# Gates' products spread over the heads of differential attention, with their sigmoid finished on DVE

## The chip, the cores and the metric

The kernel runs on one core of a Trainium2 chip. The metric is the device time of one execution in microseconds (us), as the median of several runs. TensorE multiplies and turns tiles, ACT (ScalarE) copies and does exponentials, DVE (VectorE) does elementwise work, POOL (GpSimd) does small elementwise work and issues stores, SP (SyncE) issues loads. The engines run their own programs in order and meet in semaphores.

## The reference

One layer of an encoder on 512 tokens of width 1024, all in float32. After an RMS norm one projection gives q, k, v of differential attention (8 heads), the latents of a second attention (MLA), and two gates of 1024 columns each:

```python
z = h @ w_in[l]
z_qa, z_ka, z_va, z_cq, z_ckv, z_kr, z_g = jnp.split(z, IN_OFFSETS, axis=-1)
o_a = diff_attention(q_a, k_a, v_a, lam, lam_init, g_subln[l])
o_b = mla_attention(z_cq, z_ckv, z_kr, positions, g_q[l], g_kv[l], w_uq[l], w_ukv[l])
gates = jax.nn.sigmoid(z_g + b_gates[l]).reshape(b, s, 2, d)
merged = gates[:, :, 0] * (o_a @ w_o_diff[l]) + gates[:, :, 1] * (o_b @ w_o_mla[l])
x = x + merged @ w_out[l]
x = x + moe_ffn(rms_norm(x, g_ffn[l]), ...)
```

Differential attention computes two softmax maps a head and applies their weighted difference to v. The mixture of experts (top 4 of 32) follows and takes the larger part of the time; the change does not touch it.

## The kernel before

Every float32 product is made of three products of halves: a tile is split into hi (ACT copies it to the fp32r type) and lo (DVE or POOL subtracts), and TensorE adds hi*hi, hi*lo and lo*hi. Weights stream in chunks of 128x2048 values (1 MB) through a ring of four raw tiles; `act_split` and `dve_split` make whi and wlo (two of each). `GROUPS` lists the projections as groups of two chunks: 4 rotary groups (q, k), 2 value groups, 3 latent groups, 4 gate groups (w_in's last 2048 columns), then 7 groups that need the latents. The list sets the order on every engine. A group fills four PSUM banks, the next one the other four; ACT evacuates them, for a gate group with a sigmoid and bias, and POOL stores the result to DRAM (`gT_scratch` for the gates).

Then come the two attentions, q, k and v of a head being loaded again from DRAM by SP. In differential attention a head has four units of 128 queries. For a unit TensorE makes both score tiles (`pe_scores`, banks 0 to 3 by turns), DVE takes the maxima (`dve_top`), ACT the exponentials (`act_exp`) and the scaled second map (`act_term`), DVE combines the two (`dve_combine`), TensorE turns the map (`pe_turn`, banks 4 and 5 by turns), ACT and DVE evacuate it as aT_hi and aT_lo (`act_map`, `dve_map`), and TensorE applies it to v for two units at a time (`pe_values`, bank 6) for the head before. `pe_squares` sums the squares of a finished head in one-column matmuls (bank 7). `act_next` splits q and k of the next head, and in the last head those of head 0 of latent attention. All four engines' programs are written out by `one_da(h, ...)`, for the middle heads as a hardware loop.

In the output stage (`dve_output`) four groups of two chunks (21.8 us of TensorE each, w_o_mla and w_o_diff for each half of the columns) are multiplied by their gates, loaded back into the one tile gstage, summed into mtmp and split into mT_hi and mT_lo; two groups of w_out tiles take these. A group's banks come free (`oset_free`) with its product by the gate.

## Time and profile before

| | us |
|---|---|
| median of 3 runs (1993.59 to 2000.27) | 1996.61 |
| the profiled execution: time | 1999.97 |
| its span | 1998.1 |
| projections, up to the last projection matmul | 426.8 |
| differential attention | 428.9 to 545.0 |
| TensorE busy in the span | 1862.7 |
| DVE, ACT busy in the span | 1444.1, 1196.0 |

The span is from the first to the last instruction of the profiled execution, whose own time is 1.9 us longer. Shares of busy time are averages over stages; the stage tells what is waited for.

### The profile page before, as it was taken

What the parts mean: (1) busy time and instruction counts of PE and PEld (TensorE: products, weight loads), DVE (VectorE), ACT (ScalarE), POOL (GpSimd) and SP (SyncE); (2) the same over time, 40 slices, a digit from 0 to 9 for tenths busy, and PEclk for the clock granted to TensorE, in tenths of its full rate; (3) what the DMA queues carried; (4) which work ended last, traced back from release to release, by engine and by line L of the source; (5) the groups of instructions that cost most, each with busy time, mean ns of one, the idle gap of its engine ahead of it and who ended that gap; (6) DMA issues with size and microseconds to landing.
All of it is one profiled execution on the core that took longest, in us unless ns stands there. A gap on an engine that the chain in (4) does not pass through costs nothing.

```text
span 1998.1 us, 25763 instructions
## 1 busy us (share of the span) xinstructions
PE 1862.7 (93%) x8871; PEld 1537.4 (77%) x8871; DVE 1444.1 (72%) x1121; ACT 1196.0 (60%) x1046; POOL 259.3 (13%) x253
## 2 busy tenths in 40 slices
PE   5999998988887999789999999999999999999993
PEld 4888886766676788668888888888888888888882
DVE  4221312338878644779999999999999999999992
ACT  3332423348855322457777777777777776777772
POOL 0000000012244100421121111101001010100101
PEclk9999998988888999789999999999999999999997
DMA  5333343631222344479999999999999999999993
GB/s 194 127 127 131 106 147 75 204 132 53 69 63 69 142 174 175 160 274 401 389 392 385 395 387 391 390 385 387 381 389 374 392 380 382 384 379 388 375 357 116
DMA packets 184418, 530.67 MB, mean 266 GB/s; under 512 B 21761, under 2 KB 45860, under 8 KB 184374
## 3 DMA queue, kind: packets, MB, share of 16 engines
q1 hardware_dynamic: 169494, 485.13, 64.3%
q0 software_dynamic: 14880, 44.95, 8.1%
q8 instruction: 29, 0.48, 0.1%
q14 instruction: 15, 0.12, 0.0%
HBM read 495.84 MB, written 42.63 MB: 269 GB/s over the span
## 4 chain that ended last, share of the span: by engine, by line
PE 53%; DMA 1%; ACT 1%; issue 1%; DVE 1%; POOL 0%; POOLq 0%; ACTq 0%; DVEq 0%
PE ps L1838 33%; PE ps L1841 17%; PE ps L1824 1%; PE ps L1816 1%; DMA raw<-in_w_down 1%; PE ps L1863 0%; ACT mwhi L1367 0%; DMA y_scratch<-ye,sidx 0%; ACT whi L1367 0%; DVE x L1631 0%; DMA x<-y_scratch 0%; DMA lists<-table_scratch 0%; ACT ye L1392 0%; DVE mwlo L1528 0%; POOL stat L1736 0%
## 5 line engine op out<-in xcount | busy, mean ns | idle before, releaser
L1528 DVE TENSOR_TENSOR wlo<-raw,whi 128x2048 fp32r<-128x2048 f32 x128 | 293.1, 2290 | 23.5 <-ACT whi L1367 22.9
L1528 DVE TENSOR_TENSOR mwlo<-mraw,mwhi 128x2048 fp32r<-128x2048 f32 x128 | 290.2, 2288 | 26.9 <-ACT mwhi L1367 25.0
L429 DVE TENSOR_TENSOR wlo<-raw,whi 128x2048 fp32r<-128x2048 f32 (+2 forms) x46 | 100.5, 2187 | 276.9 <-ACT whi L423 276.4
L1528 DVE TENSOR_TENSOR mwlo<-raw,mwhi 128x2048 fp32r<-128x2048 f32 x128 | 287.3, 2286 | 8.1 <-ACT mwhi L1367 6.3
L1367 ACT ACTIVATE mwhi<-mraw 128x2048 fp32r<-128x2048 f32 x128 | 242.9, 1913 | 80.2 <-DMA mraw<-in_w_down 39.4
L1367 ACT ACTIVATE whi<-raw 128x2048 fp32r<-128x2048 f32 x128 | 245.4, 1918 | 53.2 <-DMA raw<-in_w_down 27.7
L1367 ACT ACTIVATE mwhi<-raw 128x2048 fp32r<-128x2048 f32 x128 | 242.5, 1914 | 20.3 <-PE ps L1841 6.5
L1838 PE MATMUL ps<-mwhi,xT_hi 128*128 128x512 f32 x760 | 239.1, 396 | 7.6 <-DVE mwlo L1528 7.4
L423 ACT ACTIVATE whi<-raw 128x2048 fp32r<-128x2048 f32 (+2 forms) x46 | 84.1, 1833 | 260.2 <-PE ps L470 147.0
L1838 PE MATMUL ps<-mwlo,xT_hi 128*128 128x512 f32 x760 | 235.2, 391 | 0.0
L1841 PE MATMUL ps<-mwhi,xT_lo 128*128 128x512 f32 x760 | 235.2, 391 | 0.0
L1838 PEld LDWEIGHTS ps<-mwhi,xT_hi 128*128 128x128 f32 x760 | 140.9, 189 | 42.7 <-DVE mwlo L1528 12.4
L1838 PEld LDWEIGHTS ps<-mwlo,xT_hi 128*128 128x128 f32 x760 | 143.4, 189 | 30.4
L1841 PEld LDWEIGHTS ps<-mwhi,xT_lo 128*128 128x128 f32 x760 | 143.2, 188 | 30.2
L468 PE MATMUL ps<-whi,hT_hi 128*128 128x512 f32 (+1 forms) x288 | 110.7, 384 | 3.2 <-DVEq L2105 3.2
L470 PE MATMUL ps<-whi,hT_lo 128*128 128x512 f32 (+1 forms) x288 | 110.2, 383 | 0.0
L469 PE MATMUL ps<-wlo,hT_hi 128*128 128x512 f32 (+1 forms) x288 | 110.1, 382 | 0.0
L1379 ACT ACTIVATE xT_hi<-ps 128x1024 fp32r<-128x1024 f32 x33 | 33.8, 1023 | 98.2 <-PE ps L1816 98.1
L877 DVE TENSOR_REDUCE soft<-ps 128x2 f32<-128x1024 f32 x48 | 58.7, 1222 | 40.0 <-PE ps L658 23.4
L1838 PE MATMUL ps<-mwhi,aT_hi 128*128 128x512 f32 x264 | 84.3, 400 | 2.5 <-DVE aT_lo L1586 2.5
L1706 POOL COPY gidx<-lists 128x4 int32 x31 | 16.5, 531 | 517.3 <-PE ps L1816 494.1
L1838 PE MATMUL ps<-whi,xT_hi 128*128 128x512 f32 x264 | 82.3, 393 | 0.0
(316 smaller groups left out, 3771.2 us busy)
## 6 DMA issues: line engine op xcount, KB each, us to landing
raw<-in_w_up SPq DMA_DIRECT2D x126, 1024.0 KB, 9.4
raw<-in_w_gate SPq DMA_DIRECT2D x66, 1024.0 KB, 11.6
mraw<-in_w_down SPq DMA_DIRECT2D x64, 1024.0 KB, 12.4
raw<-in_w_down SPq DMA_DIRECT2D x64, 1024.0 KB, 11.9
mraw<-in_w_gate SPq DMA_DIRECT2D x62, 1024.0 KB, 11.0
raw<-in_w_in SPq DMA_DIRECT2D x24, 1024.0 KB, 5.3
raw<-in_w_uq SPq DMA_DIRECT2D x18, 256.0 KB, 3.7
qkT_scratch<-ostage POOLq DMA_DIRECT2D x4, 1024.0 KB, 8.7
```

The costliest lines, as they stand in the source:

```text
L423: nc.scalar.activation(pair_of(n)[0][:, 0:per * w], raw[n % RAW][:, 0:per * w], ACT.Copy).then_inc(hi_done, 1)
L429: nc.vector.tensor_tensor(pair_of(n)[1][:, 0:per * w], raw[n % RAW][:, 0:per * w], pair_of(n)[0][:, 0:per * w].bitcast(F32), ALU.subtract) ...
L468: nc.tensor.matmul(o, ah, wh[:, kk, :], start=first, stop=False)
L469: nc.tensor.matmul(o, ah, wl[:, kk, :], start=False, stop=False)
L470: mm = nc.tensor.matmul(o, al, wh[:, kk, :], start=False, stop=last)
L877: nc.vector.tensor_reduce(s[:, 0:2], ps[:, 2 * (u % 2):2 * (u % 2) + 2, :], AX_X, ALU.max).then_inc(kd.topped, 1)
L1367: nc.scalar.activation(mwhi[slot_of(g, c, MSPL)][:], mraw[slot_of(g, c, MRAW)][:], ACT.Copy).then_inc(m_hi_done, 1)
L1379: nc.scalar.activation(xT_hi[:].rearrange("p k t -> p (k t)"), ps[:, 6:8, :].rearrange("p b n -> p (b n)"), ACT.Copy).then_inc(x_hi, 1)
L1528: nc.vector.tensor_tensor(mwlo[s][:], mraw[r][:], mwhi[s][:].bitcast(F32), ALU.subtract).then_inc(m_lo_done, 1)
L1816: mm = nc.tensor.transpose(ps[:, 6 + k // 4, (k % 4) * P:(k % 4 + 1) * P], xe[:, k * P:(k + 1) * P], ident[:])
L1838: nc.tensor.matmul(ps[:, bank + n, :], hi[:, k, :], w[s][:, kk * D + 512 * n:kk * D + 512 * n + 512], start=first and w is mwhi, stop=False)
L1841: mm = nc.tensor.matmul(ps[:, bank + n, :], lo[:, k, :], mwhi[s][:, kk * D + 512 * n:kk * D + 512 * n + 512], start=False, stop=last)
```

## The change

- The latent groups are made first, and the gate groups are no longer in the projections. There are eight gate groups of one chunk each (8 row blocks by 256 columns), one a head of differential attention. `gate(h, i, k0)` does six matmuls for each two row blocks of half i of head h's gates, into bank 5 (i = 0) or 7 (i = 1); `gates(u)` puts twelve of them behind the scores of unit u (in head 0 half 0 stands ahead of all scores, and six follow each unit).
- With banks 5 and 7 used so, turned maps of differential attention use bank 4 alone (`turn_banks`), and the squares go to bank 4 as well and are copied out by DVE (`dve_squares`).
- ACT evacuates a half's product as exp(-(z + b)) (`open_gate`), two a head; POOL stores it (`store_gate`). DVE turns it into the gate in the output stage: it adds 1 and takes the reciprocal of the loaded 128x2048 tile.
- ACT does the first exponentials of a head ahead of the evacuation of the older head's third map, and splits the next gate chunk behind the values' copy; DVE splits it behind the maximum of unit 1.
- Tiles of differential attention lie elsewhere (daq, dak, dav), since hT is still needed; those of latent attention stay where hT is and are loaded after the last gate matmul.
- The middle heads of differential attention are written out, not looped.

```diff
+    for c in range(0, C_W, 512):
+        g.append(dict(w="w_in", col=C_COL + c, kt=KD, src="h", kind="latent", row=c, n=min(512, C_W - c)))
...
+def groups_of_gates():
+
+    return [dict(w="w_in", col=G_COL + 2 * P * n, kt=KD, src="h", kind="gate", row=2 * P * n, n=2 * P) for n in range(HEADS)]
...
+    daq_raw = at("daq_raw", 119, [P, SEQ])
+    dak_raw = at("dak_raw", 121, [P, SEQ])
+    dav_raw = at("dav_raw", 123, [P, NT, P])
+    daq, dak = [[[at(f"da{n}{s}{i}", kb + 4 * i + 2 * (s == "lo"), [P, SEQ], F32R) for s in ("hi", "lo")] for i in range(2)]
+                for n, kb in (("q", 125), ("k", 133))]
+    dav = [[at(f"dav{s}{i}", 141 + 4 * i + 2 * (s == "lo"), [P, NT, P], F32R) for s in ("hi", "lo")] for i in range(2)]
+    gout = [at(f"gout{i}", 193 + 2 * i, [P, SEQ]) for i in range(2)]
...
+            k.turn_banks = 1 if name == "da" else 2
+            k.raws = [daq_raw, dak_raw] if name == "da" else [q_raw, k_raw, r_raw]
+            k.parts = [daq, dak] if name == "da" else [qs, ks, rs]
+            k.v_raw, k.vs = (dav_raw, dav) if name == "da" else (v_raw, vs)
...
+                if kd is da:
+                    sp.wait_ge(chunk_used, GCH)
+                sp.dma_start(kd.v_raw[:], values[0]).then_inc(kd.v_in, 16)
...
+                for h in range(1, HEADS):
+                    sp.wait_ge(da.hi, da.loads * h)
+                    sp.wait_ge(da.lo, da.loads * h)
+                    for dst, src in qk_of(h):
+                        sp.dma_start(dst, src).then_inc(da.qk_in, 16)
+                    sp.wait_ge(da.v_lo, h)
+                    sp.dma_start(dav_raw[:], values[h]).then_inc(da.v_in, 16)
+                    sp_chunk(sp, GCH + RAW + h - 1)
+                sp_chunk(sp, GCH + RAW + HEADS - 1)
...
+            sp.wait_ge(chunk_used, PCH)
+            first_head()
...
-                pool_qk(pool, kd, n, 1 - p)
+                if kd is da:
+                    pool_qk(pool, kd, n, 1 - p)
+                store_gate(2 * h)
+                if kd is not da:
+                    pool_qk(pool, kd, n, 1 - p)
...
+            if h < HEADS - 1:
+                pe.wait_ge(da.map_lo, NT * (h + 1) + 2)
+            else:
+                pe.wait_ge(ml.map_lo, 1)
             for t in range(NT):
-                mm = nc.tensor.matmul(ps[:, 7, bass.ds(NT * h + t, 1)], osq[:, t * P:(t + 1) * P], onec[:, 0:1],
-                                      start=True, stop=True)
...
 
+            def gate(h, i, k0):
+
+                n = GCH + h
+                if k0 == 0:
+                    pe.wait_ge(lo_done, n + 1)
+                    if h:
+                        pe.wait_ge(gate_out, 2 * h + i - 1)
+                wh, wl = [b[:].rearrange("p (k c) -> p k c", k=KD) for b in pair_of(n)]
+                o = ps[:, 5 + 2 * i, :]
+                for k in (k0, k0 + 1):
+                    w_h, w_l = wh[:, k, i * P:(i + 1) * P], wl[:, k, i * P:(i + 1) * P]
+                    nc.tensor.matmul(o, w_h, hT_hi[:, k, :], start=k == 0, stop=False)
+                    nc.tensor.matmul(o, w_h, hT_lo[:, k, :], start=False, stop=False)
+                    mm = nc.tensor.matmul(o, w_l, hT_hi[:, k, :], start=False, stop=k == KD - 1)
+                if k0 == KD - 2:
+                    mm.then_inc(gate_made if i == 0 else chunk_used, 1)
...
+                def gates(u):
+                    if first:
+                        gate(h, 1, 2 * u)
+                    else:
+                        gate(h, u // 2, 4 * (u % 2))
+                        gate(h, u // 2, 4 * (u % 2) + 2)
+
+                if first:
+                    for k in range(0, KD, 2):
+                        gate(h, 0, k)
                 pe_scores(pe, da, h, p, 0, first)
+                gates(0)
                 if not first:
                     pe_turn(pe, da, h - 1, 2, False)
                     pe_values(pe, da, h - 1, 1 - p, 0, is1(h))
...
+            def open_gate(f):
+                if f % 2:
+                    act.wait_ge(chunk_used, GCH + f // 2 + 1)
+                else:
+                    act.wait_ge(gate_made, f // 2 + 1)
+                if f >= 2:
+                    act.wait_ge(gate_stored[f % 2], 16 * (f // 2))
+                nc.scalar.activation(gout[f % 2][:], ps[:, 5 + 2 * (f % 2), :], ACT.Exp,
+                                     bias=cols[:, BG + f:BG + f + 1], scale=-1.0).then_inc(gate_out, 1)
+
             def one_da(h, p, first):
                 if not first:
                     act_term(act, h - 1, 3, False)
+                act_exp(act, da, h, 0, first)
+                if not first:
                     act_map(act, da, h - 1, 2, is1(h))
+                    open_gate(2 * h - 1)
+                act_v(act, da, h, p)
+                if h < HEADS - 1:
+                    act_split(act, GCH + h + 1)
                 if first:
+                    open_gate(0)
                     for s in range(2):
                         act.wait_ge(stored[s], 16 * ((len(STORES) - s + 1) // 2))
-                act_exp(act, da, h, 0, first)
...
                 act_exp(act, da, h, 2, first)
                 if not first:
                     act_take(act, da, h - 1, is1(h))
+                    open_gate(2 * h)
                 act_term(act, h, 2, first)
                 act_map(act, da, h, 1, first)
                 act_exp(act, da, h, 3, first)
...
+        def dve_squares(dve, h):
+
+            dve.wait_ge(squared, h + 1)
+            nc.vector.tensor_copy(msr[:, NT * h:NT * (h + 1)], ps[:, 4, 0:NT]).then_inc(sq_taken, 1)
...
+                dve.wait_ge(gate_in, 16 * (n + 1))
+                link(nc.vector.tensor_scalar(gstage[:], gstage[:], 1.0, None, ALU.add))
+                link(nc.vector.reciprocal(gstage[:], gstage[:]))
                 wait_group(dve, j - 1)
                 if g["kind"] == "merge_b":
```

Three places in the programs. The first is ACT in the last head (head 7) of differential attention: from the exponentials of unit 0 (before) and the store tile of a gate (after) to the evacuation of map 0. Before:

```order
L785 ACTIVATE probs,soft<-ps,soft 128x512 x2
L602 ACTIVATE vhi_104<-v_raw 128x512
L896 ACTIVATE aterm<-probs,soft 128x512
L797 ACTIVATE aT_hi<-ps 128x4x128
L785 ACTIVATE probs,soft<-ps,soft 128x512 x2
L593 ACTIVATE qhi_94<-q_raw 128x512
L593 ACTIVATE khi_98<-k_raw 128x512
L593 ACTIVATE rhi_106<-r_raw 128x512
L896 ACTIVATE aterm<-probs,soft 128x512
L797 ACTIVATE aT_hi<-ps 128x4x128
```

After (L917 is `open_gate`, L623 the copies of q, k and r of latent attention, gout the tile that goes to DRAM):

```order
L917 ACTIVATE gout_107<-ps,cols 128x512
L632 ACTIVATE davhi_104<-dav_raw 128x512
L1003 ACTIVATE aterm<-probs,soft 128x512
L886 ACTIVATE aT_hi<-ps 128x4x128
L874 ACTIVATE probs,soft<-ps,soft 128x512 x2
L623 ACTIVATE qhi_112<-q_raw 128x512
L623 ACTIVATE khi_116<-k_raw 128x512
L623 ACTIVATE rhi_124<-r_raw 128x512
L1003 ACTIVATE aterm<-probs,soft 128x512
L886 ACTIVATE aT_hi<-ps 128x4x128
```

The copies qhi, khi and rhi stand at the same place of the queue in both, ahead of the term of unit 1 and the map; in the kernel after, their source is loaded behind the last gate matmul.

The second is TensorE at the end of head 1 of differential attention: the last scores or gate matmul, the turn of unit 1 (L681, L733), the squares (L706, L762) and the next head's scores. Before:

```order
L658 MATMUL ps<-khi_100,qlo_97 128x512 x2
L681 MATMUL ps<-ident,amap 128x128 x4
L706 MATMUL ps<-onec,osq 128x1 x4
L530 UNCONDITIONAL_BRANCH
L530 ISA
L649 ISA
L658 MATMUL ps<-khi_98,qhi_94 128x512 x2
```

After (L798 and L799 are the gates of the next head):

```order
L800 MATMUL ps<-hT_hi,wlo_69 128x512
L733 MATMUL ps<-ident,amap 128x128 x4
L762 MATMUL ps<-onec,osq 128x1 x4
L700 MATMUL ps<-dakhi_98,daqhi_94 128x512 x2
L700 MATMUL ps<-daklo_99,daqhi_94 128x512 x2
L700 MATMUL ps<-dakhi_98,daqlo_95 128x512 x2
L798 MATMUL ps<-hT_hi,whi_66 128x512
L799 MATMUL ps<-hT_lo,whi_66 128x512
```

Gate matmuls stand now ahead of the turn and behind the scores, and the squares stay between the turn and the next scores, with the bank of that turn as their target.

The third is DVE in the output stage, with the splits of the second group's chunks, the first product by a gate, and the splits of the third group. Before:

```order
L429 TENSOR_TENSOR wlo_68<-raw_64,whi_66 128x2048
L429 TENSOR_TENSOR wlo_69<-raw_65,whi_67 128x2048
L1147 TENSOR_TENSOR mtmp<-ps,gstage 128x2048
L429 TENSOR_TENSOR wlo_68<-raw_62,whi_66 128x2048
L429 TENSOR_TENSOR wlo_69<-raw_63,whi_67 128x2048
```

After:

```order
L445 TENSOR_TENSOR wlo_68<-raw_64,whi_66 128x2048
L445 TENSOR_TENSOR wlo_69<-raw_65,whi_67 128x2048
L1264 TENSOR_SCALAR gstage<-gstage 128x2048
L1265 RECIPROCAL gstage<-gstage 128x2048
L1270 TENSOR_TENSOR mtmp<-ps,gstage 128x2048
L445 TENSOR_TENSOR wlo_68<-raw_62,whi_66 128x2048
L445 TENSOR_TENSOR wlo_69<-raw_63,whi_67 128x2048
```

The addition and the reciprocal of the gate tile have come between the splits and the product; the next splits stand behind both.

## Rows read from the trace of the kernel before

**Rows 1.** The page's part 1: busy time, share of the span, instructions of each engine
```profile
PE 1862.7 (93%) x8871; PEld 1537.4 (77%) x8871; DVE 1444.1 (72%) x1121; ACT 1196.0 (60%) x1046; POOL 259.3 (13%) x253
```

**Rows 2.** Windows by stage: length, each engine's busy us, granted clock, DMA share, GB/s
```profile
428.90:545.00 116.10, 89.68 (x536) 67.62 (x537) 95.42 (x187) 100.72 (x227) 32.48 (x26) 0.82 0.21 66
...
655.00:760.00 105.00, 101.20 (x469) 83.80 (x468) 54.58 (x39) 30.72 (x24) 5.56 (x17) 1.00 0.44 156
...
28.00:31.00 3.00, 3.00 (x9) 2.32 (x8) 2.75 (x6) 0.99 (x1) 0.00 (x0) 0.50 0.01 4
```

**Rows 3.** Timeline of ACT in the gates' projections: start, us, idle before
```profile
267.20 1.92 ACT L423 ACTIVATE whi<-raw 128x2048 fp32r<-128x2048 f32 x1 [8.96 <-PE ps L477]
```

**Rows 4.** Timelines of ACT and TensorE at both ends of differential attention
```profile
426.85 1.88 ACT L2009 ACTIVATE ostage<-ps 128x2048 f32<-128x2048 f32 x1 [7.66 <-PE ps L470]
...
428.94 0.50 PE L658 MATMUL ps<-khi,qhi 64*128 64x512 f32 x2 [2.13 <-issue]
...
545.03 0.77 PE L665 MATMUL ps<-khi,qhi 128*128 128x512 f32 x1
```

**Rows 5.** Timeline of TensorE in differential attention: scores, values, squares
```profile
533.93 0.51 PE L658 MATMUL ps<-khi,qhi 64*128 64x512 f32 x2
...
535.43 0.50 PE L658 MATMUL ps<-khi,qhi 64*128 64x512 f32 x2
...
466.41 0.36 PE L697 MATMUL ps<-aT_hi,vhi 128*128 128x256 f32 x1
...
468.01 0.50 PE L658 MATMUL ps<-khi,qhi 64*128 64x512 f32 x2
...
486.17 1.05 PE L706 MATMUL ps<-onec,osq 128*128 128x1 f32 x8 [0.20 <-ACT osq L806]
```

**Rows 6.** Timelines of ACT and DVE in one unit of differential attention
```profile
460.66 0.60 ACT L797 ACTIVATE aT_hi<-ps 128x512 fp32r<-128x512 f32 x1 [0.19 <-PE ps L681]
461.15 0.69 ACT L785 ACTIVATE probs<-ps,soft 128x512 f32<-128x512 f32 x1
...
461.29 0.69 DVE L929 TENSOR_TENSOR aT_lo<-ps,aT_hi 128x512 fp32r<-128x512 f32 x1 [0.27 <-ACT aT_hi L797]
```

**Rows 7.** Timelines of SP, ACT and POOL: latent attention's loads and splits
```profile
579.84 0.33 SPq L574 DMA_DIRECT2D q_raw<-qnT_scratch  x1
...
585.78 0.63 ACT L593 ACTIVATE qhi<-q_raw 128x512 fp32r<-128x512 f32 x1 [1.46 <-DMA r_raw<-qrT_scratch]
...
539.70 1.29 POOL L617 TENSOR_TENSOR klo<-k_raw,khi 128x512 fp32r<-128x512 f32 x1
```

**Rows 8.** Timelines of DVE and SP in the output stage; DMA issues with us to landing
```profile
692.70 2.28 DVE L1147 TENSOR_TENSOR mtmp<-ps,gstage 128x2048 f32<-128x2048 f32 x1
...
753.76 2.29 DVE L1153 TENSOR_TENSOR gstage<-ps,gstage 128x2048 f32<-128x2048 f32 x1 [10.52 <-PE ps L477]
...
695.07 0.37 SPq L1042 DMA_DIRECT2D gstage<-gT_scratch  x1
...
gstage<-gT_scratch SPq DMA_DIRECT2D x2, 1024.0 KB, 5.8
```

**Rows 9.** DVE by instruction: min/median/max ns of a line; groups with mean ns
```profile
L886 DVE RECIPROCAL soft<-soft x32: 151/166/167, 435.2 to 545.9; 128x2 f32<-128x2 f32 x32
...
L1508 DVE RECIPROCAL stat<-stat x1: 178/178/178, 820.5 to 820.5; 128x4 f32<-128x4 f32 x1
...
L2142 DVE TENSOR_SCALAR stat<-stat x1: 170/170/170, 233.8 to 233.8; 128x4 f32<-128x4 f32 x1
...
L1160 DVE TENSOR_TENSOR mT_lo<-mtmp,mT_hi 128x2048 fp32r<-128x2048 f32 x2 | 4.6, 2292 | 4.3 <-ACT mT_hi L1111 4.3
...
L2095 DVE TENSOR_SCALAR xrows<-xrows,stat 128x1024 f32<-128x1024 f32 x4 | 2.7, 750 | 1.3 <-POOL stat L1927 1.3
```

**Rows 10.** Timeline of TensorE where it starts again after a gap
```profile
26.35 0.50 PE L468 MATMUL ps<-whi,hT_hi 128*128 128x512 f32 x1 [3.17 <-DVEq L2105]
...
666.40 0.47 PE L475 MATMUL ps<-om_hi,whi 128*128 128x512 f32 x1 [1.85 <-DVE oraw L949]
```

More of the change, by code:

```diff
@@ L81, in groups_of_projection @@
         g.append(dict(w="w_in", col=2 * QK_W + 512 * n, kt=KD, src="h", kind="rows", dst="va", row=512 * n, n=512))
-    for c in range(0, C_W, 512):
-        g.append(dict(w="w_in", col=C_COL + c, kt=KD, src="h", kind="latent", row=c, n=min(512, C_W - c)))
-    for n in range(2 * D // 512):
-        g.append(dict(w="w_in", col=G_COL + 512 * n, kt=KD, src="h", kind="gate", dst="gT", row=512 * n, n=512))
     for n in range(2):
@@ L112, in hybrid_encoder_layer @@
     OG = groups_of_output()
-    GROUPS = PG + OG
+    FG = groups_of_gates()
+    GROUPS = PG + FG + OG
     NPG = len(PG)
+    NOG = NPG + len(FG)
     chunks = []
     for j, g in enumerate(GROUPS):
-        per = 4 if g["kt"] % 4 == 0 else 3
+        per = KD if g["kind"] == "gate" else 4 if g["kt"] % 4 == 0 else 3
         g["chunks"] = []
@@ L125, in hybrid_encoder_layer @@
             chunks.append((j, k0, per))
-    PCH = GROUPS[NPG]["chunks"][0]
+    GCH = GROUPS[NPG]["chunks"][0]
+    PCH = GROUPS[NOG]["chunks"][0]
     WCH = len(chunks)
     for k0 in (0, 4):
-        for j in (NPG + 4, NPG + 5):
+        for j in (NOG + 4, NOG + 5):
             GROUPS[j]["chunks"].append(len(chunks))
@@ L577, in sp_attention @@
                 sp.dma_start(v_raw[:], v).then_inc(kd.v_in, 16)
-            sp.wait_ge(v_seen, (HEADS - 1) * (1 if kd is da else 2))
+            sp.wait_ge(v_seen, HEADS - 1)
         def raws(kd):
-            return [q_raw, k_raw, r_raw][:kd.loads]
+            return kd.raws
         def parts(kd, p):
-            return [qs[p], ks[p], rs[p]][:kd.loads]
+            return [b[p] for b in kd.parts]
         def act_qk(act, kd, h, p, scored, count):
@@ L637, in one_mla @@
                 pool_v(pool, ml, h, p)
-            heads_loop(pool, one_da)
+            for h in range(HEADS):
+                one_da(h, h % 2, h == 0)
+            store_gate(2 * HEADS - 1)
             heads_loop(pool, one_mla)
@@ L712, in pe_rms @@
             pe.wait_ge(rbc_ready, h + 1)
-            if not first:
+            if first:
+                pe.wait_ge(gate_out, 2 * HEADS)
+            else:
                 pe.wait_ge(normed, h)
@@ L735, in one_da @@
                 pe_scores(pe, da, h, p, 1, first)
+                gates(1)
                 if not first:
@@ L738, in one_da @@
                 pe_scores(pe, da, h, p, 2, first)
+                gates(2)
                 pe_turn(pe, da, h, 0, first)
@@ L742, in one_da @@
                 pe_scores(pe, da, h, p, 3, first)
+                gates(3)
                 pe_turn(pe, da, h, 1, first)
@@ L766, in one_mla @@
                     pe_rms(pe, h - 1, is1(h))
-            heads_loop(pe, one_da)
+            for h in range(HEADS):
+                one_da(h, h % 2, h == 0)
             heads_loop(pe, one_mla)
@@ L862, in one_mla @@
                     act_take(act, ml, h - 1, is1(h))
-            heads_loop(act, one_da)
+            for h in range(HEADS):
+                one_da(h, h % 2, h == 0)
             heads_loop(act, one_mla)
@@ L998, in one_mla @@
                     dve_repeat(dve, h - 1, is1(h))
-            heads_loop(dve, one_da)
+            for h in range(HEADS):
+                one_da(h, h % 2, h == 0)
             heads_loop(dve, one_mla)
@@ L1036, in sp_output @@
                 if n == 0:
+                    for i in range(2):
+                        sp.wait_ge(gate_stored[i], 16 * HEADS)
                     sp.wait_ge(ml.summed, 2 * HEADS)
@@ L1913, in _ @@
             sp_start(sp)
-            for n in range(RAW, PCH + RAW):
-                if n == PCH:
-                    sp_attention(sp, da, first_only=True)
+            for n in range(RAW, GCH + RAW):
                 sp_chunk(sp, n)
@@ L1997, in finish @@
                         nc.scalar.sem_inc(c_rows, 1)
-                elif g["kind"] == "gate":
-                    wait_stage(act, j)
-                    for f in range(4):
-                        c = BG + g["row"] // P + f
-                        ins = nc.scalar.activation(ostage[store_no[j] % 2][:, f, :], ps[:, 4 * s + f, :], ACT.Sigmoid,
-                                                   bias=cols[:, c:c + 1])
-                        link(ins)
-                    nc.scalar.sem_inc(stage_full, 1)
-                    nc.scalar.sem_inc(set_free[s], 1)
                 else:
@@ L2175, in _ @@
                             dve_split(dve, n)
+                else:
+                    dve_split(dve, GCH)
                 if j >= 1:
```

106 lines of the change are left out of this document (65 added, 41 removed).

## Prediction

> **What bounds the kernel now.** I read the page first, then the windows by stage, then the timelines of the engines around the gates' products, in differential attention and in the output stage. TensorE is busy 93% of the span [rows 1], so only work that it does not wait for can be won. The windows show where it waits: in differential attention (428.9 to 545.0) it is busy 89.7 of 116.1 us at a granted clock of 0.82, and ACT with 100.7 us and DVE with 95.4 us set the pace; in the output stage (655 to 760) it is busy 101.2 of 105 us at 1.00 [rows 2]. In the projections it runs without a gap: ACT waits 8.96 us for a chunk's last use, and 8.96 + 1.92 = 10.88 us is the time of one chunk of 48 matmuls [rows 3]. The gates are eight such chunks, 87.0 us.
>
> **Part 1: 87.0 us leave the projections.** The 384 matmuls go into the heads of differential attention, 48 to a head. Nothing else is lost there: the latent groups come first now, and their scaling lies beside the rotary groups as it lay beside the gates.
>
> **Part 2: the entry.** Before, TensorE idles 2.13 us between its last projection and the first scores, waiting for the last evacuation (1.88 us) [rows 4]. Now ACT first splits q and k of head 0 (it has to wait for the projection's last chunk, since the new tiles lie where cT_hi was): two 128x512 copies of about 0.6 us ahead of that evacuation. Entry 3.3 us.
>
> **Part 3: a middle head.** TensorE's own pieces at full clock [rows 5]: scores plus turn 533.93 to 535.43, 1.5 us, four times: 6.0; a half of the values 466.41 to 468.01, 1.6 us, twice: 3.2; squares 1.05; together 10.2. The gates add one chunk, 10.9 us. Of these 21.1 us I take 20.8, since a piece's first matmul waits some hundredths for its weights less where gates stand ahead of it. ACT's load becomes 100.7/8 + 1.92 (split) + 2 x 0.7 (gates' exponentials) = 15.9 us a head, DVE's 95.4/8 + 2.29 = 14.2 [rows 2, 3, 6, 9]: TensorE becomes the bound, if nothing stalls it. I walked one head through: each turn stands behind 2.7 us of gates or more, and needs a map that ACT and DVE finish in that time, although a split of 1.92 + 2.29 us now stands in their queues. The exception is at the head's end. Differential attention now has one bank for turned maps (bank 4) and the squares go to that bank too, so pe_squares waits until the map just turned is evacuated: 0.19 + 0.60 us on ACT, then 0.27 + 0.69 us on DVE [rows 6], 1.8 us with nothing else for TensorE. A middle head is 20.8 + 1.8 = 22.6 us, six of them 135.6.
>
> **Part 4: head 0.** It has 5.4 us of gates ahead of the scores and no older head between the units. Behind its first exponentials ACT does the values' copy, a split and a gate before the term of unit 0, and DVE a split before the combination: the turn of unit 0 is ready about 3 us late, that of unit 1 waits little. Walking it through gives 21.5 us, 1.5 of them for half clock after the entry's gap.
>
> **Part 5: the change to latent attention.** q_raw, k_raw and r_raw of latent attention lie where hT_hi is, which the gates read up to the last unit of head 7. SP issues these loads only after the last gate matmul, 19.1 us into head 7; from the first issue to the copy that needs all of them it takes 585.78 - 579.84 = 5.9 us [rows 7]. ACT has that copy (act_next) in its queue ahead of the term of unit 1, so behind it stand the term, two exponentials, the takes and a gate. Turn 1 then comes at about 29.5 us. POOL has the store of gate 14 ahead of the three splits (1.29 us each [rows 7]) and this gate is behind ACT's exponentials of unit 2 and the takes: gate at 31, store 32, splits to 35.6. The first scores of latent attention start 35.6 us after head 7's. Before, those loads were hidden.
>
> **Sum of the attention.** 3.3 + 21.5 + 135.6 + 35.6 = 196.0 us from the last projection to latent attention, against 545.03 - 426.81 = 118.2 [rows 4]: 77.8 more, 87.0 less, -9.2 us.
>
> **The clock.** After a gap of 3.17 us TensorE restarted at full clock and fell to half for 3 us (28 to 31 at 0.50); after one of 1.85 us it stayed at 1.00 [rows 2, 10]. The end of a head now has turn, 1.8 us of wait and 1 us of squares in one-column matmuls, between these two. A stretch of 3.3 us at half clock in dense work costs 1.6 us. I take half of that a head for seven heads: +5.6 us (bounds 0 and 11). Attention: -3.6 us.
>
> **Part 6: the output stage.** The stored gates are now exp(-z); DVE adds 1 and takes the reciprocal of 128x2048, four times, in place, after the group's two splits and ahead of the product. No reciprocal of that size is in the trace. An ordinary two-operand operation on 128x2048 is 2.29 us. RECIPROCAL takes 166 ns in the median for two elements a partition and 178 ns for four, while the ordinary TENSOR_SCALAR takes 170 ns at four [rows 9]. Low bound: the ordinary pace, 2.2 us. Slope of its two rows: 12 ns for two more elements, 6 ns each, where the ordinary 2.29 us is 1.1 each: 2048 x 6 = 12.3 us. I take this, since these are the only rows of the same operation, though they differ by a few ns. High bound: eight passes, 17 us (rival 2). The addition is at most 1.5 us, twice the 0.75 of TENSOR_SCALAR 128x1024 [rows 9]. With it, by the times of before (692.70 the first product; TensorE's groups 666.4, 688.5, 710.3, 732.1, 753.8; 21.8 us each):
> - first product ends 692.8 + 1.5 + 12.3 + 2.5 = 709.1; the split for the third group follows it, 711.4, needed at 710.3: 1.1 us.
> - second gate loads meanwhile (5.8 us [rows 8]); second split 714.5, add, reciprocal 728.4, product, sum, ACT's 1.9 and DVE's 2.3 us of mT_lo to 737.7, split 740.0, while TensorE ends its group at 733.2: 6.8 us.
> - third: split 742.3, reciprocal 756.2, product 758.6, two wo splits 763.1; fourth gate to 764.6, reciprocal 778.8, product 781.1. TensorE ends the fourth group at 761.8, and its first pair of w_out tiles at 772.7; the second pair needs the banks that the fourth product frees (before: 753.76 + 2.29 [rows 8]), 8.4 us.
> Together 16.3 us; nothing later absorbs it, since all that follows starts from these tiles. The cost begins at 2.3 ns an element (4.7 us an instruction), where the third group's split is first late.
>
> **Forecast.** -3.6 + 16.3 = +12.7 us on the profiled execution's 1999.97 us, which lies 3.4 us above the median of the runs; on the median 1996.61 that is 2009 us.
>
> **Rivals.**
> 1. The reciprocal runs at the ordinary pace (chance 0.33). Each output group then has about 3.6 us more of DVE, and DVE had 10.52 us of waiting ahead of the last product [rows 8]: hidden. Left is the attention, -3.6 us (1993 us), and -9 (1988) if the clock stays full. This decides the sign; the point is 2.3 ns an element. For it: against the ordinary row of four elements the reciprocal's is 8 ns longer and its row of two is 4 ns shorter than 170, little to build 10 us on. Against it: the slope.
> 2. The reciprocal goes eight times through each element (0.14): 8 x 2.29 us less the start, 17 us. The same walk gives stalls of 5.6, 12.0, 3.4 and 13.7 us, 35 together, total +31: 2028 us. The Trainium skill, "VectorE: DVE Perf Modes", section "First, the fixed hardware budget", says that the reciprocal uses an iterative divide with a repeat count of 8. By that rule the change would be slower by about 31 us; the two short rows here lie between it and the ordinary pace, and do not settle it.
> 3. The interleaved heads do not run at full clock (0.08). At the 0.82 of before [rows 2] the 20.8 us of a head become 25.4, seven heads 32 us more instead of 5.6: with the forecast's reciprocals +39, 2036 us. Against it: gates fill most of the gaps that stand in rows 2 as idle.
> The forecast itself has 0.45; its own range is 2001 to 2018 (clock 0 to 11 us, reciprocals 14 to 19). The change not doing what it says is no case here: the order shows the gates between the units.
>
> **How the numbers follow.** The range takes the forecast, most of rival 2 and rival 1 down to its full-clock end: 1988 to 2030 us. A measurement of this kernel tells about 0.3%, 6 us, from no change. Rival 1 gives faster in half of its chance (0.16), the forecast hardly (0.03), other ways 0.02: 0.21. Within 6 us: the rest of rival 1 and the good end of the forecast, 0.23. Slower: 0.56.
>
> **What the profile after would show.** Right: RECIPROCAL 128x2048 near 12 us each, TensorE waiting for DVE's split in the third and fourth output groups and for the fourth product; heads 22 to 24 us apart; squares waiting for aT_lo 1.8 us; one TensorE gap of about 10 us in head 7 after the last gate, until the copies of q, k, r, and a second ahead of latent attention's first scores that ends at POOL's splits. Wrong would be: reciprocals of 2 us, or heads of 25 us with a clock near 0.8, or turns waiting in every unit, which would say that ACT's queue with the split and the gates, not TensorE, sets a head.

## The result, and the profile after

The changed kernel takes 2017.16 us in the median of four runs (2015.79 to 2018.61), the kernel before 1997.10 on the same chip: a ratio of 1.0101 [1.0082, 1.0120]. It is slower by 20 us; 12.7 were forecast. The profiled execution took 2015.79 us, its span is 2014.0. The two profiled executions, before and after, differ by 15.9 us in span; the account by stages below is of these two.

The page's part 1, to be read against [rows 1]:

```profile
PE 1860.8 (92%) x8871; PEld 1528.7 (76%) x8871; DVE 1516.0 (75%) x1138; ACT 1191.0 (59%) x1044; POOL 260.2 (13%) x265
```

TensorE has the same 8871 matmuls and 2 us less of busy time. DVE has 72 us more, and of these the four reciprocals are 51.8 and the four additions 4.9.

TensorE's timeline at the entry, against [rows 4]: start, us, idle before.

```profile
339.58 0.47 PE L798 MATMUL ps<-hT_hi,whi 128*128 128x512 f32 x1 [3.16 <-issue]
...
341.23 0.63 PE L798 MATMUL ps<-hT_hi,whi 128*128 128x512 f32 x1
```

The last projection matmul ends at 336.42 us instead of 426.81: 90.4 us earlier. The first gate matmul follows 3.16 us later. From 341.2 on the matmuls start 0.43 us apart instead of 0.23: the clock has fallen to half.

The windows of the interleaved heads, of half-clock stretches, and of the output stage, against [rows 2]: length, each engine's busy us, granted clock, DMA share, GB/s.

```profile
361.13:504.79 143.66, 134.01 (x721) 104.03 (x720) 99.85 (x161) 98.32 (x199) 30.05 (x30) 0.94 0.31 107
341.20:343.80 2.60, 2.60 (x8) 1.99 (x7) 0.00 (x0) 0.00 (x0) 0.00 (x0) 0.50 0.88 351
480.80:482.60 1.80, 1.80 (x7) 1.06 (x8) 0.20 (x1) 0.58 (x1) 0.00 (x0) 0.50 0.00 0
...
735.00:739.00 4.00, 2.76 (x7) 2.21 (x8) 4.00 (x3) 1.32 (x2) 0.00 (x0) 0.50 1.05 396
739.00:760.00 21.00, 21.00 (x92) 17.31 (x91) 20.17 (x5) 2.68 (x2) 0.00 (x0) 0.97 0.21 67
776.00:780.00 4.00, 2.95 (x7) 2.37 (x8) 3.23 (x2) 0.44 (x1) 0.00 (x0) 0.50 0.02 4
```

Heads 1 to 6 (361.13 to 504.79) run at 0.94 instead of 0.82, and TensorE is busy 134.0 of 143.7 us; the seam of two heads and the output stage each have stretches at 0.50.

TensorE at a head's end (here from head 5 to head 6), the clean pieces of a unit first:

```profile
477.43 0.39 PE L800 MATMUL ps<-hT_hi,wlo 128*128 128x512 f32 x1
477.66 0.60 PE L733 MATMUL ps<-ident,amap 128*128 128x128 f32 x4
479.76 1.02 PE L762 MATMUL ps<-onec,osq 128*128 128x1 f32 x8 [1.50 <-DVE aT_lo L1036]
480.72 0.79 PE L700 MATMUL ps<-dakhi,daqhi 64*128 64x512 f32 x2
481.31 0.63 PE L700 MATMUL ps<-daklo,daqhi 64*128 64x512 f32 x2
```

The turn, 1.50 us of wait for aT_lo, the squares, and then scores that take 0.79 and 0.63 us where 0.50 and 0.40 are normal. The first scores of heads 2 to 7 start at 384.53, 408.61, 432.64, 456.68, 480.72 and 504.79: 24.05 us a head.

The last head and the change to latent attention, against [rows 4, 7]. Timelines of SP, ACT, TensorE, POOL and DVE:

```profile
525.93 0.34 SPq L574 DMA_DIRECT2D q_raw<-qnT_scratch  x1
...
531.29 0.63 ACT L623 ACTIVATE qhi<-q_raw 128x512 fp32r<-128x512 f32 x1 [13.02 <-DMA r_raw<-qrT_scratch]
...
535.49 1.12 PE L733 MATMUL ps<-ident,amap 128*128 128x128 f32 x4 [9.65 <-DVE amap L1016]
...
538.90 1.84 PE L762 MATMUL ps<-onec,osq 128*128 128x1 f32 x8 [2.29 <-DVE aT_lo L1036]
541.57 0.79 PE L707 MATMUL ps<-khi,qhi 128*128 128x512 f32 x1 [0.83 <-POOL rlo L647]
...
537.23 0.55 POOL L656 DMA_DIRECT2D gT_scratch<-gout  x1 [23.27 <-ACT gout L917]
537.79 1.29 POOL L647 TENSOR_TENSOR qlo<-q_raw,qhi 128x512 fp32r<-128x512 f32 x1
...
538.67 3.40 DVE L1016 SCALAR_TENSOR_TENSOR amap<-probs,soft,aterm 128x512 f32<-128x512 f32 x1
```

SP issues at 525.93, 21.1 us into head 7; ACT has the data at 531.29; TensorE waits 9.65 us for the turn of unit 1, then 2.29 us, then for POOL's splits. Latent attention starts 36.8 us after head 7. While POOL splits, one combination on DVE (L1016) takes 3.40 us instead of 0.74.

DVE and TensorE in the output stage, against [rows 8, 9], and TensorE's waits there (us in total, times, longest):

```profile
661.95 0.47 PE L491 MATMUL ps<-om_hi,whi 128*128 128x512 f32 x1 [1.85 <-DVE oraw L1056]
...
707.47 0.47 PE L491 MATMUL ps<-om_hi,whi 128*128 128x512 f32 x1 [1.72 <-DVE wlo L445]
...
736.24 0.77 PE L491 MATMUL ps<-od_hi,whi 128*128 128x512 f32 x1 [6.72 <-DVE wlo L445]
...
688.25 1.22 DVE L1264 TENSOR_SCALAR gstage<-gstage 128x2048 f32<-128x2048 f32 x1
689.51 12.95 DVE L1265 RECIPROCAL gstage<-gstage 128x2048 f32<-128x2048 f32 x1
702.49 2.29 DVE L1270 TENSOR_TENSOR mtmp<-ps,gstage 128x2048 f32<-128x2048 f32 x1
705.03 2.29 DVE L445 TENSOR_TENSOR wlo<-raw,whi 128x2048 fp32r<-128x2048 f32 x1 [0.25 <-DVE mtmp L1270]
...
774.65 2.29 DVE L1275 TENSOR_TENSOR gstage<-ps,gstage 128x2048 f32<-128x2048 f32 x1
...
795.70 1.29 DVE L1574 TENSOR_TENSOR x<-x,ps 128x512 f32<-128x512 f32 x2 [7.50 <-PE ps L1195]
...
PE ps L491 <- DVE wlo L445: 8.4, 2, 6.7
PE ps L1193 <- DVEq L1276: 6.1, 1, 6.1
```

The first x behind the output stage in the kernel before, for the last row of DVE above:

```profile
781.03 1.28 DVE L1452 TENSOR_TENSOR x<-x,ps 128x512 f32<-128x512 f32 x2 [13.71 <-PE ps L1074]
```

A reciprocal of 128x2048 takes 12.95 us. The first product starts 9.8 us later than in [rows 8], the last one (L1275) 20.9 us, although the stage's first matmul (661.95) is 4.45 us earlier than in [rows 10]. The third group waits 1.72 us and goes on at full clock (0.47 us); the fourth waits 6.72 us and goes on at half (0.77 us).

### The profile page after: what moved, and what is told of

Same layout as the page of the kernel before. It is cut to its first block, busy times and chain, and to the rows that moved or that the text cites. A ratio compares the mean times of both kernels' runs of the same rounds, so it can differ in the third digit from the quotient of the medians.

```text
span 2014.0 us, 25567 instructions
## 1 busy us (share of the span) xinstructions
PE 1860.8 (92%) x8871; PEld 1528.7 (76%) x8871; DVE 1516.0 (75%) x1138; ACT 1191.0 (59%) x1044; POOL 260.2 (13%) x265
## 4 chain that ended last, share of the span: by engine, by line
PE 53%; DMA 2%; DVE 0%; issue 0%; ACT 0%; POOL 0%; POOLq 0%; SPq 0%; ACTq 0%; DVEq 0%
PE ps L1960 34%; PE ps L1963 17%; PE ps L1938 1%; PE ps L1946 1%; DMA y_scratch<-x 1%; PE ps L1985 0%; DMA xe<-h_scratch,gidx 0%; DMA y_scratch<-ye,sidx 0%; DVE x L1753 0%; DMA x<-y_scratch 0%; DMA lists<-table_scratch 0%; DVE mwlo L1650 0%; ACT mwhi L1489 0%; POOL stat L1858 0%; DVE aT_lo L1708 0%
## 5 line engine op out<-in xcount | busy, mean ns | idle before, releaser
L984 DVE TENSOR_REDUCE soft<-ps 128x2 f32<-128x1024 f32 x48 | 58.4, 1218 | 38.5 <-PE ps L700 25.4
L1036 DVE TENSOR_TENSOR aT_lo<-ps,aT_hi 128x512 fp32r<-128x512 f32 x64 | 42.6, 686 | 58.6 <-ACT aT_hi L886 58.6
L874 ACT ACTIVATE probs<-ps,soft 128x512 f32<-128x512 f32 x96 | 65.0, 685 | 30.5 <-DVE soft L986 29.5
```

The source lines that it names most:

```text
L874: nc.scalar.activation(probs[:, u % 2, j, :], ps[:, 2 * (u % 2) + j, :], ACT.Exp, bias=soft[:, u % 2, 2 + j:3 + j], scale=kd.scale, accum_ ...
L984: nc.vector.tensor_reduce(s[:, 0:2], ps[:, 2 * (u % 2):2 * (u % 2) + 2, :], AX_X, ALU.max).then_inc(kd.topped, 1)
L1036: nc.vector.tensor_tensor(aT_lo[:, :, sl], ps[:, 4 + t % kd.turn_banks, :].rearrange("p (k q) -> p k q", k=NT), aT_hi[:, :, sl].bitcast(F3 ...
```

## Experiments

A difference is counted from the kernel before on the same chip. "After" is the changed kernel. Theory A was that the reciprocals make the change slow and that the gates in the heads gain a little; theory B that the interleaving itself loses.

### 1. After, without the reciprocals

The gate tile holds 1 + exp(-z) here, not its inverse, so the gates' values are others; all else is the same.

```diff
                 link(nc.vector.tensor_scalar(gstage[:], gstage[:], 1.0, None, ALU.add))
-                link(nc.vector.reciprocal(gstage[:], gstage[:]))
```

> The kernel after without its four reciprocals of gstage (the gate factor stays 1 + exp(-z), so this part of the result is another; nothing else is changed). Theory (the reciprocals hold DVE's queue and make TensorE wait in the output stage): about 19 us less than the kernel after, some 1998 us, within 0.3% of before; no wait of TensorE for DVE's splits between the output groups. Rival (DVE had room for them, and the time is lost in the new waits of the attention): at most 3 us less, 2014 us or more.

Measured: 2000.86 us against 1999.42, ratio 1.0006 [0.9995, 1.0017]. The whole loss is gone with four instructions. In the profile the output stage, from its first matmul to the first x, lasts 114.63 us, as in the kernel before; in the changed kernel it is 133.75. But no gain is left either: the interval reaches from -1.0 to +3.4 us, where -3.6 was the forecast for the attention.

### 2. Before, with the addition and the reciprocal

The converse: the sigmoid's tile, already a gate, gets 1 added and is inverted, so the gates' values are others. The waits for the tile's load (`gate_in`), which stood further down, move up with them; everything else is as before.

```diff
+                dve.wait_ge(gate_in, 16 * (n + 1))
+                link(nc.vector.tensor_scalar(gstage[:], gstage[:], 1.0, None, ALU.add))
+                link(nc.vector.reciprocal(gstage[:], gstage[:]))
                 wait_group(dve, j - 1)
...
-                    dve.wait_ge(gate_in, 16 * (n + 1))
...
-                    dve.wait_ge(gate_in, 16 * (n + 1))
```

> The kernel before with the addition and the reciprocal of gstage at the place where the kernel after has them, and nothing else of the change (its gates are so turned a second time, another result in this part). Theory: the attention's part plays no role, the output stage alone gives +17 to +20 us, some 2015 us. Rival (the reciprocals are hidden in an output stage as it was): 1997 to 2000 us.

Measured: 2018.71 us, ratio 1.0093 [1.0072, 1.0113], +18.6 us [14.4, 22.6] with no product of a gate moved. TensorE's waits in its output stage are those of the changed kernel:

```profile
PE ps L475 <- DVE wlo L429: 8.4, 2, 6.7
PE ps L1072 <- DVEq L1155: 6.2, 1, 6.2
```

In its profile the stage is 135.05 us, 20.4 longer than before. That is 1.3 us more than in the changed kernel, and the clock accounts for it: behind the stage's first wait, 1.85 us as in [rows 10], the clock fell here, and there it did not.

```profile
666.04 0.47 PE L475 MATMUL ps<-om_hi,whi 128*128 128x512 f32 x1 [1.85 <-DVE oraw L949]
...
666.90:670.00 3.10, 3.10 (x9) 2.43 (x8) 1.79 (x2) 2.89 (x1) 0.19 (x2) 0.50 1.08 367
```

The two runs together say: the additions and reciprocals cost 18.6 us wherever the gates are made, and without the reciprocals the rest of the change is about nothing in sum. Theory B falls as the cause of the loss.

### 3. After, with the sigmoid on ACT in the output stage

ACT stores z + b in the heads and applies the sigmoid to the loaded tile, 128x2048 at once. DVE does neither the addition nor the reciprocal and waits for the sigmoid instead, and the bias is no longer negated.

```diff
-                nc.scalar.activation(gout[f % 2][:], ps[:, 5 + 2 * (f % 2), :], ACT.Exp,
-                                     bias=cols[:, BG + f:BG + f + 1], scale=-1.0).then_inc(gate_out, 1)
+                nc.scalar.activation(gout[f % 2][:], ps[:, 5 + 2 * (f % 2), :], ACT.Identity,
+                                     bias=cols[:, BG + f:BG + f + 1], scale=1.0).then_inc(gate_out, 1)
...
+            def open_stage(n):
+                act.wait_ge(gate_in, 16 * (n + 1))
+                nc.scalar.activation(gstage[:], gstage[:], ACT.Sigmoid).then_inc(gate_sig, 1)
```

> The kernel after with z + b stored as it is and the sigmoid done by ACT on the loaded gstage tile, behind the splits of each output group; DVE does neither the addition nor the reciprocal. ACT waits 9 us for each chunk in this stage, and one such pass over 128x2048 is about 1.9 us (with one table load of 1.3 us). Theory: as without reciprocals, 1996 to 2000 us. Rival (ACT's queue, which also holds mT_hi and the wo splits, now makes TensorE wait): 2003 us or more.

Measured: 2001.36 us, ratio 1.0015 [1.0000, 1.0030]. The sigmoid on ACT and the table load ahead of the first one:

```profile
L1237 ACT ACTIVATE gstage<-gstage x4: 1898/1908/1919, 690.7 to 743.2; 128x2048 f32<-128x2048 f32 x4
L1237 ACT ACT_TABLE_LOAD  x1: 1283/1283/1283, 689.4 to 689.4; - x1
```

ACT needs 1.91 us for what costs DVE 1.22 + 12.95, plus 1.28 us once for the table, and the one wait that it causes is 0.9 us of DVE. The forecast gain of moving the gates still does not show.

### 4. After, with the squares one piece later

The squares of head h-2 go behind the first scores and gates of head h (those of head 6 behind the first scores of latent attention), so that they no longer stand right behind the turn whose bank they share.

```diff
                 gates(0)
+                if h >= 2:
+                    pe_squares(pe, h - 2)
...
                 pe_turn(pe, da, h, 1, first)
-                if not first:
-                    pe_squares(pe, h - 1)
...
                 pe_scores(pe, ml, h, p, 0, first)
                 if first:
+                    pe_squares(pe, last - 1)
```

> The kernel after with the squares of a head issued behind the next head's first scores and gates, not ahead of them, so that the wait for bank 4 lies beside matmuls. Theory: the gap of 1.5 us at each head's end goes, and with it the half-clock stretch behind it (1.5 us more): 8 to 19 us less than the kernel after, about 2004 us, heads 21.5 to 23 us apart instead of 24.05. Rival (the wait only moves to the next turn, which needs the copied squares, and the clock falls anyway): 0 to 3 us less, 2014 us or more.

Measured: 2004.80 us, ratio 1.003 [1.002, 1.004], against 1.0101 [1.0082, 1.0120] of the changed kernel and 1.0123 [1.0110, 1.0137] of its repetition (run 5): 0.7 to 0.9% of the time, 14 to 19 us. In the profile latent attention starts 16.9 us earlier (524.66 against 541.57). The window of its heads 1 to 6, and its squares:

```profile
361.00:488.00 127.00, 124.58 (x712) 97.75 (x708) 97.98 (x157) 96.53 (x193) 30.11 (x30) 1.00 0.35 120
...
449.22 0.95 PE L762 MATMUL ps<-onec,osq 128*128 128x1 f32 x8
...
450.51 0.63 PE L733 MATMUL ps<-ident,amap 128*128 128x128 f32 x4 [0.35 <-DVE msr L1062]
```

The clock is 1.00 instead of 0.94, the squares wait for nothing, and a head is 21.3 us instead of 24.05, 2.7 us less: 1.5 of the wait and some 1.5 of half clock behind it, less 0.35 for a turn that now waits for the squares' copy (msr). So the middle heads did hold a gain, and one small wait each, with what it did to the clock, had eaten it.

### 5 and 6. After once more, and with the first exponentials behind the map

Run 5 is the changed kernel itself. Run 6 has this edit:

```diff
+                if not first:
+                    act_map(act, da, h - 1, 2, is1(h))
                 act_exp(act, da, h, 0, first)
                 if not first:
-                    act_map(act, da, h - 1, 2, is1(h))
                     open_gate(2 * h - 1)
```

> The kernel after itself, as the measure for the runs beside it: 1.0% above the kernel before, some 2017 to 2019 us.

> The kernel after with one part undone: ACT does the evacuation of the older head's third map ahead of a head's first exponentials, as in the kernel before. Theory (TensorE sets a head, and these exponentials are wanted only at unit 2, some 6 us later): no difference to the kernel after, within 2 us. Rival (the order of ACT's queue is what keeps the heads at 24 us): heads 0.5 to 1 us longer, 4 us or more in all.

Measured: the changed kernel 2022.44 us, 1.0123 [1.0110, 1.0137]; with the older order 2019.36, 1.0104 [1.0090, 1.0119]. The repetition lies above the 2017 to 2019 us that were expected: the changed kernel's own two series differ by 0.2%. The intervals of runs 5 and 6 overlap. From head 3 on the heads are 24.0 to 24.2 us apart in both profiles, but for one of 25.4 in each. Heads 1 and 2 are 22.5 us each with the older order and 23.5 and 24.2 in run 5. The clock is part of that: at the end of head 1 the squares of run 6 wait their 1.50 us, and TensorE goes on at full clock (the timeline's row and the window of the 4 us behind it):

```profile
382.75 1.02 PE L762 MATMUL ps<-onec,osq 128*128 128x1 f32 x8 [1.50 <-DVE aT_lo L1037]
...
383.70:387.70 4.00, 4.00 (x22) 3.02 (x22) 1.46 (x3) 0.67 (x1) 0.00 (x0) 1.00 0.01 4
```

The order of the first exponentials is worth 3 us at most, and not as a gain.

### 7. After, with latent attention's copies behind the last exponentials

In head 7 ACT copies q, k and r behind the exponentials of unit 3, so the term of unit 1 no longer stands behind a load.

```diff
-                act_next(da, h, p)
+                if h < HEADS - 1:
+                    act_next(da, h, p)
...
                 act_exp(act, da, h, 3, first)
+                if h == HEADS - 1:
+                    act_next(da, h, p)
```

> The kernel after with ACT's copies of q, k and r of latent attention moved in head 7 from behind the exponentials of unit 1 to behind those of unit 3, so that the units of head 7 no longer wait for the loads (5.3 us from SP's first issue to the copies). Theory: the 9.65 us gap of TensorE before the turn of unit 1 goes; what is left is the way gate - loads - copies - POOL's splits - scores: latent attention's first scores 4 to 6 us earlier, 2012 us or so. Rival (that way is the longer one anyway): 0 to 1 us.

Measured: 2013.19 us, 1.0084 [1.0064, 1.0103]: 0.2 to 0.4% under the changed kernel's two ratios, 3 to 8 us, and the first of these (1.0101) is within the interval. The timelines of ACT and TensorE:

```profile
531.66 0.63 ACT L623 ACTIVATE qhi<-q_raw 128x512 fp32r<-128x512 f32 x1 [2.73 <-DMA r_raw<-qrT_scratch]
...
536.13 0.79 PE L707 MATMUL ps<-khi,qhi 128*128 128x512 f32 x1 [6.64 <-POOL rlo L647]
```

Head 7 to latent attention is 30.8 us instead of 36.8, 6 us less. The loads themselves are no earlier (531.66 against 531.29); what went away is the work that had been queued behind them. TensorE still waits 6.64 us for POOL's splits. In this one profile the gain does not reach the output stage, which begins only 0.3 us earlier: latent attention lasts 125.55 us from there to the output stage, against 120.38 in the changed kernel's. Two profiles of one and the same kernel, runs 8 and 10, have 121.56 and 127.48 us for that stretch, at a granted clock of 0.90 and 0.83.

### 8. The three mends together

Runs 3, 4 and 7 in one kernel.

> The sigmoid on ACT, the squares behind the next head's gates and the late copies of q, k and r together. Theory (the three costs stand in different stages and add): 18 + 14 + 5 us less than the kernel after, about 1981 us, 0.9% under the kernel before. Rival (they overlap, since with shorter heads ACT or DVE becomes the bound in differential attention): 1990 us or more.

Measured: 1978.67 us, ratio 0.9905 [0.9888, 0.9921]: faster than both kernels, 19 us below the one before. Against a mean ratio of 1.0112 of the changed kernel, runs 3, 4 and 7 took off 0.97, 0.82 and 0.28% one by one, 2.07 together, which gives 0.9905. Counted from either of its two ratios alone the sum would be 0.9927 or 0.9883. So the three costs add up within some 0.2%, and the rival of the expectation, 1990 us or more, is out.

### 9. The reciprocal in five widths

```diff
-                link(nc.vector.reciprocal(gstage[:], gstage[:]))
+                for w0, w1 in ((0, 1024), (1024, 1536), (1536, 1792), (1792, 1920), (1920, 2048)):
+                    gf = gstage[:].rearrange("p f t -> p (f t)")[:, w0:w1]
+                    link(nc.vector.reciprocal(gf, gf))
```

> The changed kernel with each of the four reciprocals of 128x2048 cut into five of 1024, 512, 256, 128 and 128 elements a partition. Theory (a price per element, 12.95 us / 2048 = 6.3 ns, and little for the start): 6.5, 3.3, 1.7, 0.85 and 0.85 us, a straight line that goes on through the 166 ns for two elements of rows 9 (so some 0.15 us fixed), together 13.3 to 13.7 us; the run some 2 to 3 us above the change's. Rival (the price depends on the size, for instance small ones at the ordinary 1.1 ns an element): 128 elements in 0.3 us or less, and the short rows of before could not have told the price of a large one.

Groups of DVE's instructions by shape: busy us, mean ns of one, idle before.

```profile
L1267 DVE RECIPROCAL gstage<-gstage 128x1024 f32<-128x1024 f32 x4 | 26.2, 6553 | 0.1
L1267 DVE RECIPROCAL gstage<-gstage 128x512 f32<-128x512 f32 x4 | 13.4, 3353 | 0.1
L1267 DVE RECIPROCAL gstage<-gstage 128x128 f32<-128x128 f32 x8 | 7.6, 953 | 0.3
L1267 DVE RECIPROCAL gstage<-gstage 128x256 f32<-128x256 f32 x4 | 7.0, 1753 | 0.1
```

6553, 3353, 1753 and 953 ns lie on one line: 6.25 ns an element and 153 ns for the start. At 2048 elements it gives 12953 ns, and the changed kernel has 12.95 us; at two elements it gives 165.5 ns, and [rows 9] have 166 in the median. So the price of a large reciprocal was readable from the short ones of the kernel before. The run, timed once, took 2030.69 us. That is 8 to 14 us above the changed kernel's medians, not 2 to 3. In its profile latent attention starts 2.9 us later than in the changed kernel's, TensorE's waits in the output stage are 18.0 us instead of 14.5, and the mixture of experts is 4 us longer; what part of it the cuts caused, a single run does not settle.

### 10 and 11. The mended kernel again, and with the older order of exponentials

Run 10 is the kernel of run 8, run 11 the same with run 6's edit.

> The kernel with the three mends (sigmoid on ACT in the output stage, squares behind the next head's first gates, latent attention's copies behind the last exponentials) once more, as the partner of the next run: 1978 to 1981 us, 0.9905 of before.

> The kernel with the three mends, and ACT's third map evacuation of the older head ahead of the first exponentials, as before the change. If the order is free (TensorE has 2.7 us of gates behind the first scores): the same as the run beside it within 0.2%. If the exponentials ahead are a loss, as the 3 us between the earlier pair hints (that pair's intervals just overlap): 3 to 4 us faster, by some 0.4 us a head, in heads of 20.9 instead of 21.3 us. If they are a gain: heads longer than 21.3 us and turns of unit 0 that wait for DVE's combination.

Measured: 1980.28 us, 0.9901 [0.9883, 0.9918], and 1981.66 us, 0.9908 [0.9887, 0.9929]. From head 2 to head 6 a head is 21.3 us in both, not the 20.9 that a loss by the new order would have given; only head 1 is shorter with the older order, 20.0 against 20.9 us. The hint of 3 us between runs 5 and 6 did not come again in the times.

## Why the prediction had the sign and the mechanism, and two sizes too small

The forecast was +12.7 us, measured +20.1 [16.4, 24.0], and in the repetition (run 5) some 24.6 [22.0, 27.4]. The loss to the reciprocals is what runs 1 and 2 show; the small gain in the attention stands in the profile and not in run 1's time. By its steps, in the profiled pair:

- **Projections.** 87.0 us forecast, 90.4 in the profile. Of the other 3.4 us, 1.4 are in the waits and transposes ahead of the groups that need the latents (310.62 to 325.52 before, 224.02 to 237.52 after). The rest is not taken apart: in the eleven profiles that have the gates in the heads the last projection matmul ends between 335.6 and 340.9.
- **Entry.** 3.3 us forecast, 3.16 measured, with half clock behind it as in [rows 2].
- **Head 0.** 21.5 us forecast, 21.55 measured.
- **A middle head: too small.** The forecast was 22.6 and 0.8 for the clock; it is 24.05. The wait of the squares was 1.50 us for the 1.8 of the forecast. The mis-sized term is the clock: half of 1.6 us was taken, between a case of [rows 2] that fell and one of [rows 10] that didn't, and the clock fell at the start of each of these heads, for 1.5 us, after 1.5 us of wait and 1 us of one-column matmuls. Run 4 takes the wait away, and the falls are gone. The step put 5.6 us on seven heads with 11 as its bound; some 10 would have been right. The fall is the rule of this place and not certain: over the seven profiles with this wait it came behind 41 of 42, and the exception is the one shown under run 6. The other edge of the estimate was less firm than one row could tell: behind the wait of [rows 10], which every kernel has (1.85 us; 1.61 in run 6), the clock stayed in 8 of the 13 profiles and fell in 5.
- **Head 7.** 35.6 us forecast, 36.8 measured. The chain (loads after the last gate matmul, copies ahead of the term, POOL's splits behind the store) is as forecast, and run 7 shows that the place of the copies is 6 us of it.
- **The attention's sum.** By the forecast's own count, 201.6 us with the clock; measured 541.57 - 336.42 = 205.15. The 3.4 us won in the projections pay for the difference: latent attention starts 3.5 us earlier than in [rows 4], as the forecast had it (-3.6). That agreement is luck: two errors of opposite sign, in one profile. Run 1, timed, finds less, +1.2 us [-1.0, 3.4]. The other profiles point the same way: over the six of kernels with the gates in the heads and without the edits of runs 4 and 7 (the changed kernel and runs 1, 3, 5, 6 and 9) latent attention starts at 543.2 in the mean against 545.4 of before and run 2, and the output stage at 665.8 against 666.2. So most of the small gain is gone by the end of latent attention, where the granted clock varies from profile to profile (0.91 in the changed kernel's, 0.88 in run 5's) and where the first turn waits for the copied squares; which of the two takes it is not shown. Behind that, the mixture of experts scatters from 1215.1 to 1222.4 us over all 13 profiles, in kernels that do not touch it. Whether the attention's gain is 3 us or nothing is below what these runs tell.
- **Reciprocals.** 12.3 us forecast by the slope of 6 ns, 12.95 measured; run 9 has the slope at 6.25. That slope was trusted with a chance of 0.45 against 0.33 for the ordinary pace, since the rows differed by a few ns only. They lie on run 9's line (165.5 and 178 ns by it, 166 and 178 in the rows), and the 170 ns of an ordinary operation said nothing of the reciprocal's pace.
- **Stalls of the output stage: too small.** 1.1 + 6.8 + 8.4 = 16.3 us forecast; the waits are 1.72, 6.72 and 6.06, 14.5 in all, nearly right. But the stage is 19.1 us longer: it began 4.45 us earlier, and the first x behind it (L1574; the same row of before is at 781.03) comes at 795.70, 14.7 us later. The missing term is again the clock. Behind each of the two long waits TensorE has some 4 us at 0.50 (735 to 739 and 776 to 780 in the windows), 2 us lost each time. 14.5 + 4 = 18.5 of 19.1. In the whole the profiled pair is -3.5 us at latent attention, another -1.0 up to the output stage, +19.1 there and +1.2 behind it, 15.9; the 20.1 of the medians contain some 4 us more that this one pair does not have.

The rivals. The ordinary pace (rival 1) is out by the row of 12.95 us; with cheap gates, run 3, its time is 2001, not 1993, since the gain that it expected in the attention does not show. Eight passes (rival 2): the Trainium skill, "VectorE: DVE Perf Modes", section "First, the fixed hardware budget", has the reciprocal as an iterative divide with a repeat count of 8. The trace agrees that it is not an ordinary pass, but not with eight of them: 6.25 ns an element is about six times the ordinary slope of 1.04 (2.29 us at 2048 elements [rows 9], 0.69 at 512 [rows 6]). Heads at 0.82 (rival 3): the clock was 0.94, on the forecast's side, but with a small part of that rival's mechanism in it.

What the profile after was to show: reciprocals near 12 us, waits for the third and fourth group and for the fourth product, heads 24 us apart, the squares' wait, and two gaps in head 7 are all there, the second with its larger part ahead of the squares (2.29 us) and 0.83 ahead of the scores. Not foreseen: the turn that waits for the copied squares (1.67 us, once, in latent attention), and DVE's combination beside POOL's splits.

## What to carry to other kernels

Price an operation that the trace has only in short form by its slope: two sizes of the same instruction give the cost per element, and the start-up cost of another instruction does not stand in for its own. Count new waits of a busy TensorE with the half-clock stretch that may come behind them: here 2 us behind waits of 6 to 7 us, 1.5 us behind 1.5 us of wait with one-column matmuls after it, nothing behind 1.72 us with dense work on both sides, and behind the 1.85 us ahead of the output stage a fall in 5 of 13 profiles. A single row in which the clock stayed up is no promise that it will. Moving one short piece out of such a place, as in run 4, was worth nearly as much as the largest fix. When work is moved into a gap-filled stage, look at what it leaves on other engines later (here a reciprocal) and at the loads that it holds back (here head 7), for both can be mended alone. And carry a gain of a few us past a stage with a varying clock only by timed runs, since one profile moves by as much.

## What the runs showed of the hardware

- RECIPROCAL of float32 on DVE: 153 ns and 6.25 ns an element, on one line from 128 to 2048 elements; 12.95 us at 2048, 5.7 times the 2.29 us of an ordinary two-operand operation of that size. A sigmoid of the same tile on ACT: 1.91 us.
- TensorE fell to half clock behind 41 of 42 waits of 1.5 us that 1 us of one-column matmuls followed (seven profiles), and stayed at 1.00 where the same squares ran without the wait (run 4). Behind 1.72 us of wait between dense groups it stayed at 1.00 (the changed kernel's profile and those of runs 2, 4, 5, 6 and 7), behind 6.72 and 6.06 us it fell. Behind the wait ahead of the output stage (1.85 us; 1.61 in run 6) it stayed in 8 profiles and fell in 5 (runs 2, 5, 7, 10 and 11).
- A DVE combination of 0.74 us took 3.40 us beside POOL's splits of 1.3 us each, and ended 0.6 us behind the last of them. In the kernel before one took 1.61 us beside the last split and ended as shortly behind it. That the splits are the cause was not tested alone.
